# Decoding old states on four column groups, 96 stacked rows for new states, masked q k blocks, and VectorE's state updates ahead of the last head's normalisation

## The chip, the cores and the metric

The kernel runs on one core of a Trainium2 chip, with its five engines: TensorE (PE), VectorE (DVE), ScalarE (ACT), GpSimd (POOL) and SyncE (SP). The metric is the device time of one execution in microseconds (us); the median of three runs is given.

## The reference

One inference step of a decoder layer for a prompt of 256 tokens and eight decoded sequences of eight tokens each. A combined projection gives q, k, v, gates and pooling inputs; a gated linear attention (GLA) with four heads and a causal pooling are merged, projected, normalised, and go through a mixture of 32 experts. Only the linear attention is touched:

```python
def step(s, inp):
    qc, kc, vc, gc = inp
    b = jnp.cumsum(gc, axis=1)
    b_ref = b[:, C // 2:C // 2 + 1]
    a = jnp.einsum('bihd,bjhd->bhij', qc * jnp.exp(b - b_ref), kc * jnp.exp(b_ref - b))
    a = jnp.where(mask, a, 0.0)
    o = (jnp.einsum('bhij,bjhv->bihv', a, vc)
         + jnp.einsum('bihd,bhdv->bihv', qc * jnp.exp(b), s))
    b_last = b[:, -1]
    s = (jnp.exp(b_last)[..., None] * s
         + jnp.einsum('bjhd,bjhv->bhdv', kc * jnp.exp(b_last[:, None] - b), vc))
    return s, o
...
o = o * lax.rsqrt(jnp.mean(jnp.square(o), -1, keepdims=True) + RMS_EPS) * gla_norm_w.astype(f32)
o = o * jax.nn.silu(g.astype(f32).reshape(B, L, GLA_HEADS, GLA_DV))
```

The prompt is cut into four chunks of 64 tokens and starts from zero states; each decoded sequence is one chunk of eight tokens and starts from a state of its own, 128 x 256 for each head.

## The kernel before

All 320 tokens (256 of the prompt, then eight sequences of eight) stand in the free dimension of transposed products: `weights_times` (L777) makes 128 output channels for 320 tokens, as eight chunks of the contraction with three products each (the weights and the activations are split into a high and a low part of a narrower type). The weights come in units of 1 MB through a ring; ScalarE makes the high part of each unit (`high_part`, L1423) and VectorE the low part (`low_part`, L1756), two units ahead.

Every engine runs one program written out by hand; there is no scheduler. TensorE's products are numbered in `PRODUCTS` (L58): product n uses PSUM bank n mod 8, and `claim` waits until the reader of product n - 8 has freed it. So the table sets which reader a product waits for.

For each of the four heads TensorE does, in this order:

- the first gate product `("g", 2h)` with, ahead of each chunk, one product of `old_states(0)` (L902): the old state of one sequence (128 x 128 of it as weights) times that sequence's eight q columns, added up in the bank of the head's output `("o", h, 0)`;
- `("kv", h, half)` (L913): the prompt's k times v for each chunk of 64 tokens, on 64 rows of the array;
- the second gate product with `old_states(1)` in the same manner;
- the outputs: masked q k blocks times v (L924) and the prompt's states times q (L927); they wait for VectorE's state updates (`sp_ready`);
- the decode batch's new states `("kvs", h, i)` (L937): keys masked for each sequence (`klm`) times v, for each state one product with the high and one with the low part of v (`v_s`), over 128 rows that hold the high and the low part of the 64 keys;
- two products for the merging gate (`ga`), and the sum of squares of the output (`rms`, L945).

VectorE's program for a head (L1850 to L1904) is: masked keys (L1853), low part of v (L1858), the first gate's product with its sigmoid (`silu`, L1846) and a low half of later weights, the prompt's states in four steps (L1871, L1874), the second gate's product and a low half, the eight updates of the decode states (L1883), two low halves, and the normalisation of the head's output (L1895 to L1903), which waits for ScalarE's root of `rms` (L1509). ScalarE copies v (L1489), takes the sigmoids (L1493, L1503), squares and copies the outputs (L1499, L1500) and takes the root.

Ahead of the heads, the q k blocks `("a", t)` are made for whole tiles of 128 (or 64) tokens (L887) and copied under a mask by VectorE (L1832); `("kt", t)` are the transposed keys (L892), copied by ScalarE (L1478). GpSimd's queue loads the old states (`load_states`) and stores the new ones (L713, L715).

In the trace an fp32 product has two rows, here called passes (one of the narrower types has one); the rows of program order in the section on the change count products.

## Time and profile before

| | |
|---|---|
| median of three runs | 1241.62 us (1241.02 to 1241.89) |
| profiled execution | 1242.01 us, of which the span is 1240.1 us |
| TensorE busy | 1166.5 us (94% of the span) |
| VectorE, ScalarE busy | 468.0 us (38%), 253.9 us (20%) |
| heads | 77.3 to 180.0 us |
| mean granted clock | 0.972 |
| DMA | 453.50 MB, 366 GB/s over the span |

How to read it: up to some 330 us the products of the mixer and the router run, from then on the experts, whose weights (about 400 MB) come through the DMA engines. The chain of waits names, from the last instruction backwards, what each step waited for. In the timeline a row is one or more instructions of one line in a row, with start and length; a matmul's length holds its way through the array, so the distance of starts is what it costs in a stream.

### The profile page before, as it was taken

Reading aid. Unit: us, or ns where it says so; the run is one execution under the profiler, and the core shown is the slowest. Engines: PE = TensorE matmul, PEld = TensorE weight load, DVE = VectorE, ACT = ScalarE, POOL = GpSimd, SP = SyncE. Lnnn points to the kernel's source line nnn. Section 1 sums busy time; section 2 is a strip of 40 time slices with the busy share of each in tenths; the row PEclk is TensorE's granted clock in tenths of the full one; section 3 lists DMA queues with packets and bytes.
Section 4 is the critical chain, followed back from the end, with each engine's and each line's share of the span. In section 5 each row is a group of like instructions: output and inputs, shape, how many; then the busy total and the mean of one; then the engine's idle time right before and its main releaser. Section 6 shows DMA issues by size and latency. Waiting matters only on the chain.

```text
span 1240.1 us, 15129 instructions
## 1 busy us (share of the span) xinstructions
PE 1166.5 (94%) x6243; PEld 644.8 (52%) x6243; DVE 468.0 (38%) x810; ACT 253.9 (20%) x421; POOL 30.0 (2%) x48
## 2 busy tenths in 40 slices
PE   9999999999999998998998979989989799899995
PEld 7999999988544432343343324333433243343333
DVE  4676565665723231314132323223121313133226
ACT  4543444411201111111010111011101011111113
POOL 0000110200000000000000000000000000000001
PEclk9999999999999998999898989989989899899998
DMA  9725544691799999999999999999999999999995
GB/s 369 262 100 216 178 149 153 255 363 69 290 429 414 409 427 430 430 431 432 433 430 432 430 434 429 433 430 433 429 433 429 433 430 433 429 434 424 428 428 203
DMA packets 27242, 453.50 MB, mean 366 GB/s; under 512 B 3341, under 2 KB 3469, under 8 KB 8248
## 3 DMA queue, kind: packets, MB, share of 16 engines
q1 hardware_dynamic: 17424, 271.75, 53.0%
q10 hardware_dynamic: 5840, 167.91, 31.5%
q0 software_dynamic: 3936, 13.25, 3.2%
q8 instruction: 31, 0.51, 0.2%
q14 instruction: 11, 0.09, 0.0%
HBM read 446.70 MB, written 6.31 MB: 365 GB/s over the span
## 4 chain that ended last, share of the span: by engine, by line
PE 71%; DMA 22%; DVE 4%; ACT 1%; issue 1%; SPq 0%; DVEq 0%; ACTq 0%
PE bank L1169 29%; PE bank L1195 13%; DMA ring<-in_w_gu 13%; PE bank L788 12%; DMA arena<-in_w_gu 8%; PE bank L1219 3%; PE bank L1142 3%; PE bank L845 2%; PE bank L878 1%; DMA arena<-in_w_gk 1%; PE bank L1181 1%; PE bank L937 1%; PE bank L924 1%; PE bank L1278 1%; PE bank L857 1%
## 5 line engine op out<-in xcount | busy, mean ns | idle before, releaser
L1169 PE MATMUL bank<-ring,arena 128*64 128x512 f32 x1504 | 344.5, 613 | 37.2 <-DMA ring<-in_w_gu 37.1
L1169 PEld LDWEIGHTS bank<-ring,arena 128*64 128x64 f32 x1504 | 111.2, 141 | 247.4 <-issue 225.7
L788 PE MATMUL bank<-arena_r,ring_r 128*128 128x320 f32 x832 | 179.2, 316 | 0.0
L1195 PE MATMUL bank<-ring,arena 128*64 128x512 f32 x752 | 171.1, 597 | 0.0
L2168 DVE SCALAR_TENSOR_TENSOR arena_r<-bank,arena,arena_r 64x512 fp32r<-64x512 f32 x62 | 46.5, 750 | 271.5 <-ACT arena_r L1623 271.1
L1169 PE MATMUL bank<-arena 128*64 128x512 f32 x544 | 129.2, 629 | 18.2 <-DMA arena<-in_w_gu 18.2
L788 PEld LDWEIGHTS bank<-arena_r,ring_r 128*128 128x128 f32 x832 | 136.2, 188 | 1.3 <-issue 0.9
L2133 DVE COPY arena<-bank 128x512 f32<-128x512 f32 x32 | 22.1, 691 | 280.6 <-PE bank L1169 280.6
L1611 ACT ACTIVATE arena<-bank 128x512 f32<-128x512 f32 x32 | 19.1, 598 | 421.0 <-PE bank L1169 421.0
L1195 PEld LDWEIGHTS bank<-ring,arena 128*64 128x64 f32 x752 | 50.5, 137 | 92.7 <-issue 90.7
L1169 PEld LDWEIGHTS bank<-arena 128*64 128x64 f32 x544 | 39.2, 144 | 97.2 <-issue 77.8
L1756 DVE TENSOR_TENSOR ring_r<-ring,ring_r 128x1024 fp32r<-128x1024 f32 x55 | 66.6, 1222 | 50.7 <-ACT ring_r L1423 50.4
L2160 DVE TENSOR_TENSOR arena<-arena,bank 128x512 f32<-128x512 f32 (+1 forms) x90 | 58.0, 685 | 68.5 <-PE bank L1219 68.1
L788 PE MATMUL bank<-ring_r 128*128 128x320 f32 x272 | 83.5, 307 | 0.0
L1623 ACT ACTIVATE arena_r<-bank,arena 64x512 fp32r<-64x512 f32 x62 | 42.3, 682 | 105.7 <-PE bank L1195 105.3
L1423 ACT ACTIVATE ring_r<-ring 128x1024 fp32r<-128x1024 f32 x55 | 57.2, 1052 | 20.7 <-PE bank L788 19.3
L788 PEld LDWEIGHTS bank<-ring_r 128*128 128x128 f32 x272 | 51.2, 188 | 0.2
L1219 PE MATMUL bank<-arena_r 128*128 128x512 f32 x180 | 49.9, 412 | 0.0
L1195 PE MATMUL bank<-arena 128*64 128x512 f32 x224 | 49.3, 592 | 0.0
L2140 DVE TENSOR_TENSOR arena<-bank,arena 128x512 f32<-128x512 f32 x64 | 41.2, 686 | 15.3 <-PE bank L1184 14.6
L1142 PEld LDWEIGHTS bank<-arena_r 128*128 128x128 f32 x336 | 41.1, 191 | 11.4 <-issue 11.4
L1219 PEld LDWEIGHTS bank<-arena_r 128*128 128x128 f32 x180 | 31.4, 188 | 29.8 <-issue 24.3
(308 smaller groups left out, 968.4 us busy)
## 6 DMA issues: line engine op xcount, KB each, us to landing
ring<-in_w_gu SPq DMA_DIRECT2D x24, 4096.0 KB, 23.4
ring<-in_w_down ACTq DMA_DIRECT2D x15, 4096.0 KB, 24.2
ring<-in_w_gu ACTq DMA_DIRECT2D x15, 4096.0 KB, 32.1
ring<-in_w_gu SPq DMA_DIRECT2D x16, 2048.0 KB, 14.1
ring<-in_w_mix SPq DMA_DIRECT2D x31, 1024.0 KB, 5.3
arena<-in_w_gu SPq DMA_DIRECT2D x7, 4096.0 KB, 23.2
ring<-in_w_down SPq DMA_DIRECT2D x11, 2048.0 KB, 23.3
arena<-in_w_gu SPq DMA_DIRECT2D x10, 2048.0 KB, 12.4
```

Of the source, the lines that this page charges most:

```text
L788: last = mm(o[:, 0:NT], w[a][:, c, f0:f0 + 128], rhs[b][:, c, :], start=c == 0 and a + b == 0, stop=c == chunks - 1 and a == 1)
L845: last = mm(o[:, 0:256], acts[c][:, t0:t0 + 128], w[:, c, :], start=c == 0, stop=c == KC - 1)
L1142: last = mm(ex[6 + c // 2][:, (c % 2) * 256:(c % 2 + 1) * 256], h_parts[a][t][:, f0:f0 + 128], onehot[:, :, t, :], start=t == 0 and a == 0 ...
L1169: last = mm(ex[i][side * CAP:(side + 1) * CAP, :], xgt[:, 2 * j + c, block * CAP:(block + 1) * CAP], w[:, c, i * D + side * 512:i * D + (s ...
L1195: last = mm(ex[4][side * CAP:(side + 1) * CAP, :], actt[:, 4 * j + c, :], w[:, c, side * 512:(side + 1) * 512], start=j == 0 and c == 0, s ...
L1219: last = mm(ex[5 + i % 3][:, :], slot_t[of_quad][:, t0:t0 + 128], res_parts[a][:, half * 512:(half + 1) * 512], start=a == 0, stop=a == 1)
L1423: A(half_of(hi, half), half_of(raw, half), ACT.Copy).then_inc(high_ready, 1)
L1623: last = A(res_parts[0][p0:p0 + CAP, side * 512:(side + 1) * 512], ex[4][side * CAP:(side + 1) * CAP, :], ACT.Copy, scale=slot_w[p0:p0 + C ...
L1756: V.tensor_tensor(half_of(lo, half), half_of(raw, half), half_of(hi, half), ALU.subtract)\
L2140: V.tensor_tensor(dst.rearrange("p (h c) s -> p h c s", h=2), ex[2 + i][:, :].rearrange("p (c h s) -> p h c s", h=2, s=CAP), bias.broadcas ...
L2160: V.tensor_tensor(piece, piece, ex[5 + i % 3][128 - n:, :], ALU.add).then_inc(added, 1)
L2168: last = V.scalar_tensor_tensor(res_parts[1][p0:p0 + CAP, f0:f0 + 512], ex[4][side * CAP:(side + 1) * CAP, :], slot_w[p0:p0 + CAP, pair:pa ...
```

## The change

1. The old states of the decode batch. In place of the 16 small products between the chunks of both gate products there are, ahead of the first gate product, eight products with q as weights (32 columns: four sequences) and a state as the moving operand (256 columns). Four of them write to different 32 rows of one bank `("os", h)`, on four column groups of the array. Each group of 32 rows then holds the outputs of four sequences with that one state, of which eight rows are its own. ScalarE copies the bank (`old_out`, in the place of `sq`); four products with 32 columns of an identity (`own_rows`) between the chunks of the second gate product pick each state's own rows, turn them and add them into the head's output banks. Since `("os", h)` is new and the output banks are claimed later, the table and with it the banks and their waits change.
2. The decode batch's new states: the keys of 32 tokens stand on 96 rows (high, high, low part) against v (high, low, high part), so one product for each state takes the place of two. There is one such set of rows for each half of the batch (`klt_s`, `v_s`), and the mask has four columns in place of eight.
3. The q k blocks are made for 64 x 64 tokens, so the blocks that the mask would clear are not made, and VectorE copies all heads at once.
4. The prompt's state products alternate between the two halves of the array's rows.
5. VectorE makes the prompt's states right behind the low part of v; the normalisation of a head moves into the next head, between that head's two gate products.

On TensorE, at the start of head 1 (`L945`/`L958` is the sum of squares of head 0, `L788`/`L793` the gate product), before:

```order
L945 MATMUL bank<-arena 128x320 x2
L902 MATMUL bank<-arena 128x8
L788 MATMUL bank<-arena_r,ring_r 128x320
L788 MATMUL bank<-ring_r 128x320
L788 MATMUL bank<-arena_r,ring_r 128x320
```

and now:

```order
L958 MATMUL bank<-arena 128x320 x2
L907 MATMUL bank<-arena 32x256 x8
L793 MATMUL bank<-arena_r,ring_r 128x320
L793 MATMUL bank<-ring_r 128x320
L793 MATMUL bank<-arena_r,ring_r 128x320 x2
```

The product ahead of each chunk is gone, and the eight column-group products stand in a row ahead of the first chunk.

On VectorE, from the end of head 0 into head 1, before (normalisation, masked keys, low part of v, gate, low half, prompt states):

```order
L1895 RECIPROCAL arena<-arena 128x320
L1900 SCALAR_TENSOR_TENSOR arena<-arena 128x320 x2
L1903 TENSOR_TENSOR arena<-arena 128x640
L1853 TENSOR_TENSOR arena_r<-arena_r,arena 128x1024
L1858 TENSOR_TENSOR ring_r<-arena,ring_r 64x256 x2
L1846 TENSOR_TENSOR arena<-arena,bank 128x320
L1756 TENSOR_TENSOR ring_r<-ring,ring_r 128x8x128
L1871 COPY arena<-bank 128x256
L1874 SCALAR_TENSOR_TENSOR arena<-arena,bank 128x256 x3
```

and now (masked keys, low part of v, prompt states, gate, normalisation, gate, low halves):

```order
L1900 TENSOR_TENSOR arena_r<-arena_r 96x512
L1900 TENSOR_TENSOR arena_r<-ring_r,arena_r 96x512
L1906 TENSOR_TENSOR ring_r<-arena,ring_r 32x256
L1907 TENSOR_TENSOR ring_r<-arena,ring_r 32x256
L1916 COPY arena<-bank 128x256
L1919 SCALAR_TENSOR_TENSOR arena<-arena,bank 128x256 x3
L1880 TENSOR_TENSOR arena<-arena,bank 128x320
L1885 RECIPROCAL arena<-arena 128x320
L1890 SCALAR_TENSOR_TENSOR arena<-arena 128x320 x2
L1893 TENSOR_TENSOR arena<-arena 128x640
L1880 TENSOR_TENSOR arena<-arena,bank 128x320
L1783 TENSOR_TENSOR ring_r<-ring,ring_r 128x8x128 x2
```

The prompt states have moved ahead of the normalisation and of the first gate's product.

On ScalarE, at the same place (the root with its table, the copies of v, the gate's sigmoid with its table), before:

```order
L1509 ACT_TABLE_LOAD
L1509 ACTIVATE arena<-bank,arena 128x320
L1489 ACTIVATE ring_r<-arena 64x256 x2
L1493 ACT_TABLE_LOAD
L1493 ACTIVATE arena<-bank 128x320
```

and now:

```order
L1536 ACT_TABLE_LOAD
L1536 ACTIVATE arena<-bank,arena 128x320
L1508 ACTIVATE ring_r<-arena 64x512
L1510 ACTIVATE ring_r<-arena 32x256 x2
L1515 ACTIVATE arena<-bank 128x2x256
L1520 ACT_TABLE_LOAD
L1520 ACTIVATE arena<-bank 128x320
```

The copy of the old states' outputs (L1515) stands between the copies of v and the table of the sigmoid.

The diff, cut to its core:

```diff
@@ -60,7 +60,7 @@
             + [x for h in range(HEADS) for x in
-               [("o", h, 0), ("o", h, 1), ("g", 2 * h), ("kv", h, 0), ("kv", h, 1), ("g", 2 * h + 1)]
+               [("os", h), ("g", 2 * h), ("kv", h, 0), ("kv", h, 1), ("o", h, 0), ("o", h, 1), ("g", 2 * h + 1)]
                + [("kvs", h, i) for i in range(4)] + [("ga", 2 * h), ("ga", 2 * h + 1), ("rms", h)]]
@@ -116,7 +116,7 @@
-    put("bmask", p[:, None] % NS // L == np.arange(B))
+    put("bmask", p[:, None] % 32 // L == np.arange(4))
@@ -263,6 +264,8 @@
+        old_out = sq[:, :, 0:2 * 128].rearrange("p v (g n) -> p v g n", g=2)
+        own_rows = ar[:, CONST:CONST + 160].rearrange("p (j k) -> p j k", k=40)[:, :, 0:8]
@@ -782,8 +787,8 @@
-                    if between is not None:
-                        between(c)
+                    if between is not None and c % 2:
+                        between(c // 2)
@@ -884,7 +889,10 @@
                 for h in range(HEADS):
-                    last = mm(o[0:n, h * n:(h + 1) * n], ke[:, h, t0:t0 + n], qe[:, h, t0:t0 + n], start=True, stop=True)
+                    for p0 in range(0, n, C):
+                        at = h * n + p0
+                        last = mm(o[p0:p0 + C, at:at + C], ke[:, h, t0 + p0:t0 + p0 + C], qe[:, h, t0 + p0:t0 + p0 + C],
+                                  start=True, stop=True)
@@ -892,28 +900,35 @@
             for h in range(HEADS):
-                outs = [claim(("o", h, vc)) for vc in range(2)]
                 pe.wait_ge(ss_in[h], 16)
-
-                def old_states(vc):
-                    def one(b):
-
-                        s0 = NP + b * L
-                        mm(outs[vc][:, s0:s0 + L], ss_st[h % 2][:, b, vc * 128:(vc + 1) * 128],
-                           q[:, h, s0:s0 + L], start=b == 0, stop=False, skip_group_check=True)
-                    return one
-                weights_times("g", 2 * h, xt, between=old_states(0))
+                o = claim(("os", h))
+                for g in range(2):
+                    for j in range(4):
+                        last = mm(o[32 * j:32 * j + 32, g * DV:(g + 1) * DV], q[:, h, NP + 32 * g:NP + 32 * g + 32],
+                                  ss_st[h % 2][:, 4 * g + j, :], start=True, stop=True)
+                last.then_inc(full(("os", h))[0], 1)
+                weights_times("g", 2 * h, xt)
...
-                for half in range(2):
-                    o = claim(("kv", h, half))
-                    for c2 in range(2):
+                pair = [claim(("kv", h, half)) for half in range(2)]
+                for c2 in range(2):
+                    for half in range(2):
                         p0 = half * C
-                        last = mm(o[:, c2 * DV:(c2 + 1) * DV], klt[p0:p0 + C, c2, h * 128:(h + 1) * 128],
+                        last = mm(pair[half][:, c2 * DV:(c2 + 1) * DV], klt[p0:p0 + C, c2, h * 128:(h + 1) * 128],
                                   v[p0:p0 + C, c2, h * DV:(h + 1) * DV], start=True, stop=True)
-                    last.then_inc(full(("kv", h, half))[0], 1)
-                weights_times("g", 2 * h + 1, xt, between=old_states(1))
+                        if c2 == 1:
+                            last.then_inc(full(("kv", h, half))[0], 1)
+                outs = [claim(("o", h, vc)) for vc in range(2)]
+                pe.wait_ge(old_ready, h + 1)
+
+                def old_states(i):
+
+                    vc, g = divmod(i, 2)
+                    s0 = NP + 32 * g
+                    mm(outs[vc][:, s0:s0 + 32], old_out[:, vc, g, :], own_rows, start=g == 0, stop=False,
+                       skip_group_check=True)
+                weights_times("g", 2 * h + 1, xt, between=old_states)
@@ -925,17 +940,15 @@
                     for half in range(2):
-                        for a in range(2):
-                            last = mm(o[:, half * DV:(half + 1) * DV], klm[:, 2 * i + half, :], v_s[h % 2][:, a, :],
-                                      start=a == 0, stop=a == 1)
+                        last = mm(o[:, half * DV:(half + 1) * DV], klm[0:96, 2 * i + half, :], v_s[h % 2][0:96, i // 2, :],
+                                  start=True, stop=True)
@@ -1475,7 +1488,13 @@
-                A(klt[:, t, :] if t < 2 else klt_s[0:NS, :], bank(("kt", t))[0:n, :], ACT.Copy).then_inc(klt_ready, 1)
+                if t < 2:
+                    A(klt[:, t, :], bank(("kt", t))[0:n, :], ACT.Copy).then_inc(klt_ready, 1)
+                    continue
+                for g in range(2):
+                    for p0 in (0, 32):
+                        last = A(klt_s[g][p0:p0 + 32, :], bank(("kt", t))[32 * g:32 * g + 32, :], ACT.Copy)
+                last.then_inc(klt_ready, 1)
@@ -1485,9 +1504,17 @@
-                for p0 in (0, NS):
-                    last = A(v_s[h % 2][p0:p0 + NS, 0, :], v[0:NS, 2, h * DV:(h + 1) * DV], ACT.Copy)
+                own = v[0:NS, 2, h * DV:(h + 1) * DV]
+                A(v_s[h % 2][0:NS, :, :], own.unsqueeze(1).broadcast_to([NS, 2, DV]), ACT.Copy)
+                for g in range(2):
+                    last = A(v_s[h % 2][NS:NS + 32, g, :], own[32 * g:32 * g + 32, :], ACT.Copy)
                 last.then_inc(vs_high, 1)
+                act.wait_ge(*full(("os", h)))
+                if h:
+                    act.wait_ge(*full(("rms", h - 1)))
+                A(old_out, bank(("os", h))[:, :].rearrange("p (g v n) -> p v g n", g=2, v=2), ACT.Copy).then_inc(old_ready, 1)
+                act.wait_ge(old_ready, h + 1)
+                act.sem_inc(freed(("os", h)), 1)
@@ -1828,15 +1855,22 @@
-                for h in range(HEADS):
-                    last = V.copy_predicated(at_[0:n, t, h * n:(h + 1) * n], m, bank(("a", t))[0:n, h * n:(h + 1) * n])
+                for p0 in range(0, n, C):
+                    rows = slice(p0, p0 + C)
+                    dst, src = [x.rearrange("p (h i) -> p h i", h=HEADS)[:, :, p0:p0 + C]
+                                for x in (at_[rows, t, 0:HEADS * n], bank(("a", t))[rows, 0:HEADS * n])]
+                    last = V.copy_predicated(dst, m[rows, p0:p0 + C].unsqueeze(1).broadcast_to([C, HEADS, C]), src)
@@ -1845,22 +1879,33 @@
                 V.tensor_tensor(gs[:, i, :], gs[:, i, :], bank(("g", i))[:, 0:NT], ALU.mult)\
                     .then_inc(freed(("g", i)), 1)
-                low_after(("g", i))
+
+            def normalised(h):
+                dve.wait_ge(freed(("rms", h)), NO[("rms", h)] // 8 + 1)
+                link(V.reciprocal(rms, rms))
+                for vc in range(2):
+                    dve.wait_ge(freed(("o", h, vc)), NO[("o", h, vc)] // 8 + 1)
+                    i = 2 * h + vc
+                    dve.wait_ge(freed(("g", i)), NO[("g", i)] // 8 + 1)
+                    last = V.scalar_tensor_tensor(ot[:, i, :], ot[:, i, :], cols[:, 20 + vc:21 + vc], rms,
+                                                  ALU.mult, ALU.mult)
+                link(last)
+                V.tensor_tensor(ot[:, 2 * h:2 * h + 2, :], ot[:, 2 * h:2 * h + 2, :], gs[:, 2 * h:2 * h + 2, :],
+                                ALU.mult).then_inc(ot_ready, 1)
...
-                V.tensor_tensor(klm, klt_s[:, h * 128:(h + 1) * 128].unsqueeze(1).broadcast_to([128, B, DK]),
-                                cst("bmask").unsqueeze(2).broadcast_to([128, B, DK]), ALU.mult)\
-                    .then_inc(klm_ready, 1)
+                for g in range(2):
+                    last = V.tensor_tensor(klm[0:96, 4 * g:4 * g + 4, :],
+                                           klt_s[g][0:96, h * 128:(h + 1) * 128].unsqueeze(1).broadcast_to([96, 4, DK]),
+                                           group_mask.unsqueeze(2).broadcast_to([96, 4, DK]), ALU.mult)
+                last.then_inc(klm_ready, 1)
                 dve.wait_ge(vs_high, h + 1)
...
+                own, parted = v[0:NS, 2, h * DV:(h + 1) * DV], v_s[h % 2]
+                V.tensor_tensor(parted[32:64, 0, :], own[0:32, :], parted[0:32, 0, :], ALU.subtract)
+                last = V.tensor_tensor(parted[0:32, 1, :], own[32:64, :], parted[32:64, 1, :], ALU.subtract)
                 last.then_inc(vs_ready, 1)
-                if h == 0:
-                    low_after(("v", 3, 2))
-                silu(2 * h)
                 if h >= 2:
                     dve.wait_ge(stored_p, 16 * (h - 1))
@@ -1876,7 +1921,14 @@
+                silu(2 * h)
+                if h == 0:
+                    low_after(("v", 3, 2))
+                else:
+                    normalised(h - 1)
                 silu(2 * h + 1)
+                for i in (2 * h, 2 * h + 1):
+                    low_after(("g", i))
                 dve.wait_ge(*full(("kvs", h, 3)))
@@ -1890,18 +1942,7 @@
-                dve.wait_ge(freed(("rms", h)), NO[("rms", h)] // 8 + 1)
-                link(V.reciprocal(rms, rms))
...
+            normalised(HEADS - 1)
```

## Rows read from the trace of the kernel before

**Rows 1.** The chain that ended last, share of the span by engine.

```profile
PE 71%; DMA 22%; DVE 4%; ACT 1%; issue 1%; SPq 0%; DVEq 0%; ACTq 0%
```

**Rows 2.** Window of head 2: us, busy of PE, PEld, DVE, ACT, POOL; clock; DMA.

```profile
128.28:154.00 25.72, 25.55 (x181) 24.04 (x180) 16.66 (x25) 11.05 (x18) 2.35 (x3) 1.00 0.51 169
```

**Rows 3.** Timeline of TensorE in head 2: start us, length us, line, operation.

```profile
130.28 0.28 PE L902 MATMUL bank<-arena 128*128 128x8 f32 x2
...
132.94 0.28 PE L902 MATMUL bank<-arena 128*128 128x8 f32 x2
...
133.69 1.14 PE L913 MATMUL bank<-arena 64*128 64x256 f32 x8
134.76 0.39 PE L902 MATMUL bank<-arena 128*128 128x8 f32 x2
...
140.03 0.31 PE L788 MATMUL bank<-arena_r,ring_r 128*128 128x320 f32 x1
140.51 1.07 PE L924 MATMUL bank<-arena 128*128 128x128 f32 x6 [0.17 <-DVE arena L1874]
...
143.88 2.16 PE L937 MATMUL bank<-ring_r,arena_r 128*128 128x256 f32 x16
145.87 0.31 PE L788 MATMUL bank<-arena_r,ring_r 128*128 128x320 f32 x1
...
152.93 1.24 PE L945 MATMUL bank<-arena 128*128 128x320 f32 x4
```

**Rows 4.** Short windows, line L1278 alone: length, PE busy (instructions in flight), clock, DMA.

```profile
1217.38:1217.42 0.04, 0.01 (x2) 1.00 2.23 922
...
1217.58:1217.62 0.04, 0.04 (x2) 1.00 0.49 205
1217.62:1217.66 0.04, 0.04 (x4) 1.00 1.73 717
```

**Rows 5.** Timeline of ScalarE, ahead of the heads and at head 3's start.

```profile
77.61 0.59 ACT L1478 ACTIVATE arena_r<-bank 64x512 fp32r<-64x512 f32 x1
...
155.91 0.53 ACT L1509 ACTIVATE arena<-bank,arena 128x320 f32<-128x320 f32 x1
156.34 0.83 ACT L1489 ACTIVATE ring_r<-arena 64x256 fp32r<-64x256 f32 x2
```

**Rows 6.** Timeline of VectorE, heads 2 and 3.

```profile
136.74 0.49 DVE L1846 TENSOR_TENSOR arena<-arena,bank 128x320 f32<-128x320 f32 x1
137.15 1.22 DVE L1756 TENSOR_TENSOR ring_r<-ring,ring_r 128x1024 fp32r<-128x1024 f32 x1
138.28 0.42 DVE L1871 COPY arena<-bank 128x256 f32<-128x256 f32 x1
138.80 1.65 DVE L1874 SCALAR_TENSOR_TENSOR arena<-arena,bank 128x256 f32<-128x256 f32 x3
...
146.08 3.22 DVE L1883 SCALAR_TENSOR_TENSOR arena<-arena,bank 128x256 f32<-128x256 f32 x8 [3.06 <-PE bank L937]
...
156.47 2.15 DVE L1895 RECIPROCAL arena<-arena 128x320 f32<-128x320 f32 x1 [0.61 <-ACT arena L1509]
...
160.45 1.22 DVE L1853 TENSOR_TENSOR arena_r<-arena_r,arena 128x1024 fp32r<-128x1024 f32 x1
```

**Rows 7.** TensorE by line and shape: count | busy us, mean ns | idle before.

```profile
L857 PE MATMUL bank<-ring,arena 128*64 128x256 f32 x64 | 7.1, 381 | 0.0
...
L887 PE MATMUL bank<-arena 128*128 128x128 f32 x16 | 1.9, 275 | 0.0
...
L887 PE MATMUL bank<-arena 128*64 128x64 f32 x8 | 0.7, 228 | 0.0
```

**Rows 8.** Windows between the mixer and the experts; columns as in rows 2.

```profile
280.00:290.00 10.00, 9.73 (x52) 8.46 (x50) 2.35 (x5) 0.48 (x2) 0.00 (x0) 1.00 0.00 2
...
340.00:350.00 10.00, 10.00 (x49) 3.36 (x47) 0.97 (x2) 0.00 (x0) 0.00 (x0) 1.00 1.01 433
```

More of the change, by code:

```diff
@@ L249, in build @@
         o_parts = (reg_r(VR, 8 * NT, 8), reg_r(OT, 8 * NT, 8))
+        group_mask = ar_r[0:96, CONST + CST["bmask"][0]:CONST + CST["bmask"][0] + 4]
         pg = (reg_r(QR, 4 * NT, 4), reg_r(KLT, 4 * NT, 4))
@@ L395, in build @@
         sq_ready = sem("sq_ready")
+        old_ready = sem("old_ready")
         ot_ready = sem("ot_ready")
@@ L927, in _ @@
                         last = mm(o[:, c * C:(c + 1) * C], sp_st[:, h % 2, c - 1, vc * 128:(vc + 1) * 128],
-                                  q[:, h, c * C:(c + 1) * C], start=False, stop=c == NP // C - 1,
-                                  skip_group_check=True)
+                                  q[:, h, c * C:(c + 1) * C], start=False, stop=c == NP // C - 1, skip_group_check=True)
                     last.then_inc(full(("o", h, vc))[0], 1)
@@ L1838, in _ @@
             dve.wait_ge(*full(("kt", 2)))
-            V.tensor_tensor(klt_s[NS:, :], bank(("kt", 2))[0:NS, :], klt_s[0:NS, :], ALU.subtract).then_inc(kls_ready, 1)
+            V.tensor_copy(group_mask, cst("bmask", p=96))
+            for g in range(2):
+                rows = slice(32 * g, 32 * g + 32)
+                last = V.tensor_tensor(klt_s[g][NS:NS + 32, :], bank(("kt", 2))[rows, :], klt_s[g][rows, :], ALU.subtract)
+            last.then_inc(kls_ready, 1)
             dve.wait_ge(kls_ready, 1)
```

18 lines of the change are left out of this document (4 added, 14 removed).

## The prediction

> **What bounds the kernel now.** I read the chain of waits first: 71% of the span is TensorE's work and 22% transfers [rows 1]. The windows show two different stages. [...] In the expert stage it is the other way round, DMA share 1.01 at 340 to 350 us, but between the two, at 280 to 290 us, the DMA share is 0.00 while TensorE is busy for 9.73 of 10 us [rows 8]: the expert weights wait for TensorE's products, so the stream that bounds the second stage starts when TensorE lets it. A shorter head stage should move everything behind it by the same amount. So I price the heads on TensorE's queue, then look for a new wait.
>
> **The change part by part.** All times are from the profiled execution (1242.01 us, span 1240.1 us), which stands 0.39 us above the median of 1241.62.
>
> Old states. A 128x8 product between two chunks of a gate product appears as two passes (an fp32 product always has two rows in the trace). A chunk of three 128x320 products takes 0.665 us with one (130.28 to 132.94, four chunks) and 0.441 us without (145.87 to 152.93, 16 chunks) [rows 3]: 0.224 us each, though it moves only eight columns, since the 128-column weights are loaded twice. Sixteen leave each head: -3.58 us. Four of 128x32 come back between chunks; they too load 128 columns twice, and I charge the same 0.22 each: +0.90. (Below: 24 more columns cost nothing beside the load; above: 0.3 each, another 0.3 a head.)
>
> Ahead of the first gate product stand eight new products, 32x256, two on each of four column groups. No row of before has 32 columns of weights. A 256-column pass occupies its group for about 0.22 us: in the last expert's output (64 columns of weights, two column groups) the trace has two passes in flight from 1217.38, still two at 1217.62, then four, the second pair beside the draining first [rows 4]. In program order the first product's two passes stand one behind the other on one group, and the second product's on the other; that two begin together and four are in flight afterwards says that each group has its own order. The state product of a prompt half (L913) says the same for row groups: four products, eight passes, from 133.60 (the end of the chunk that starts at 132.94) to 134.76, 1.16 us [rows 3], where eight in a row would need 8 x 0.22 = 1.76. Its four passes per group are 0.88 us, so 0.28 us go into entering and leaving the divided array. The new products also have four passes per group: 0.88 + 0.28, and 0.1 for two more groups that start later: **+1.25 us a head**. The ends are 1.1 (no later start) and 16 x 0.22 + 0.28 = 3.8 (no two beside each other).
>
> New states of the decode batch. 16 single-pass products (143.88 to 145.87, 1.99 us) become eight of the same 128 weight columns and 256 moving columns [rows 3]; 96 rows in place of 128 change neither. -1.0 us a head. The prompt states' products only alternate between the halves: between 0 and the 0.28 us of entering and leaving; I take -0.05 a head.
>
> Masked q k blocks, once for all heads. Before: 16 passes of 128x128 in 1.9 us and eight of 64x64 in 0.7 us [rows 7]. Now 40 passes of 64x64. At the row's 0.09 each that is 3.5 us (+0.9); 32 of them alternate between two column groups, and if these run side by side, as for the sample rows' output product (64 passes of 256 columns in 7.1 us, 0.11 each, half of a lone pass) [rows 7], they take 32 x 0.045 + 0.7 = 2.1. I take -0.5, and keep +0.9 as the end above and 40 x 0.045 = 1.8 (-0.8) below.
>
> VectorE's order. The last 128x320 product of a head's gates starts at 140.03 and should be followed 0.15 us later; the next instruction starts at 140.51, released by VectorE's state update L1874 [rows 3]. That is 0.33 us in each of heads 1 to 3: -1.0 us. The cause stands in VectorE's rows: the last head's normalisation (156.47 to 160.45) comes ahead of the masked keys, and a gate's product and a low half (0.49 and 1.22 us) ahead of the states [rows 6]. Now the states come first. **What is late next?** I count from a head's start (154.0) with the new work. TensorE: column groups to 1.25, gate product (eight chunks) to 4.8, prompt states to 5.9, second gate product with its four insertions to 10.4, outputs (140.51 to 143.88 before) to 13.8, new states to 14.8. VectorE: the states run 5.9 to 8.1 (138.28 to 140.45 before [rows 6]), 2.3 us ahead of their reader. Behind them one gate product, the normalisation (4.0), the other gate product and two low halves end at about 15.4, so the eight decode updates (3.22 us [rows 6]) start 0.6 us behind their products and end at 18.6. The banks that they free are wanted by the next head, which starts at about 22.9: covered by some 4 us; without that cover, the 4.0 us of normalisation would stand on TensorE's path in each head.
>
> The added wait. TensorE's second gate product, and behind it on its queue all the rest of the head, now waits for ScalarE's copy of the old outputs. ScalarE starts the root of the last head's norm 1.91 us into a head and is free at 2.34 [rows 5]; then come three copies of v (0.59 and twice 0.42) to 3.8 and the 128x512 copy, 0.59 by the nearest row, to 4.4. TensorE asks at 5.9: 1.5 us of cover, so nothing. SyncE and GpSimd keep their orders; the states' stores follow VectorE's and have a whole head before the next load is wanted. In head 0 two low halves for the first sigmoid gate move behind the prompt states as well; their reader stands behind the new states, some 4 us later. Smaller copies (four of 32x512, two halves of the masked keys, five masked copies for twelve) lie on engines that are busy for 11 and 17 us of a 25.7 us head [rows 2].
>
> Sum: four heads at -3.58 + 0.90 + 1.25 - 1.0 - 0.05 = -2.48 are -9.9; the waits -1.0; the q k blocks -0.5: -11.4 us, 1230.6 for the profiled execution and **1230.2 us for the median**.
>
> **The rivals.** (a) Two at a time: passes start in program order, so that a product's second pass waits for its first and holds back the next group; then only the second pass of one product and the first of the next run together. The column groups cost 16 x 0.11 + 0.28 = 2.04 us, 0.8 a head more, and the q k blocks gain nothing: -7.7, 1233.9 us. Against it stand the pairs that start together [rows 4] and the 1.16 us; for it, that no row has four groups. [...]
> (b) No overlap of 32-column groups at all: 3.8 us a head, 2.55 more: -1.2 and the q k blocks at +0.9 in place of -0.5: about 1241.8, no change.
> (c) Slower: each change of column group empties the array, as entering and leaving it does. Eight products of 0.44 us and 0.28 for each are 5.8 us a head, 4.5 more: +6.6 us, 1248 us. It decides from 4.1 us a head on, where the sum is zero. The pairs of [rows 4] alternate between groups without a gap, which speaks against it.
> (d) Swallowed: the head stage shortens, but the expert stream does not start sooner, and the time stays at 1241.6. For it: DMA share 1.01 over most of the run; against: the 0.00 just ahead [rows 8].
> (e) ScalarE's copy is more than 1.5 us later than counted; each further us costs 4 us in all. 1234 to 1238.
>
> **How the numbers follow.** Forecast 0.69, (a) 0.15, (b) 0.03, (c) 0.03, (d) 0.05, (e) 0.05. The forecast's own bounds are, below, 0.15 a head for the column groups, 0.23 a head for the prompt states and 0.3 once for the q k blocks, -1.8 in all (1228.4), and above 0.3 a head for the insertions and 1.4 once for the q k blocks (1232.8). Reaching over (a) with its q k end of +0.9 (1234.8) gives 1228.4 to 1235.0, and leaves out (b), (c), (d) and most of (e), some 0.15. Faster by over 0.2% (2.5 us, about what a measurement of this kernel can tell from no change): forecast, (a) and (e), 0.89; within: (b) and (d), 0.08; slower: (c), 0.03.
>
> **What would show it.** Heads 1 to 3 of 22.9 us in place of 25.72; the first column-group pass and the gate product behind it 1.25 us apart, with eight passes in flight (2.0 and three or four in flight for (a), 3.8 for (b)); no idle TensorE ahead of the outputs and none ahead of the second gate product; new states in 1.0 us; the q k blocks in 2.1 us; the first expert load earlier by the whole gain. I am wrong if four column groups do not run beside each other, if ScalarE comes late, or if the gain of the heads is not found again at the first expert product.

## The result and the profile after

The changed kernel takes **1227.97 us** (median of four runs, 1227.50 to 1228.75); the kernel before, beside it, 1241.76 us (1241.02 to 1242.79). The ratio is 0.989, 95% interval 0.9878 to 0.9902. The prediction was 1230.2 us in a range of 1228.4 to 1235.0: the direction is as forecast, the gain is 13.8 us where some 11.4 were expected, and the time lies 0.43 us below the range. The profiled execution took 1228.34 us.

Two windows answer to [rows 2] and [rows 8] (columns as there). The first is head 2, the second a piece of the expert stage, 13 us earlier than the one shown of before.

```profile
121.79:144.48 22.69, 22.69 (x165) 20.56 (x164) 16.55 (x26) 12.40 (x20) 2.36 (x3) 1.00 0.56 191
...
327.00:337.00 10.00, 10.00 (x49) 3.36 (x47) 0.98 (x2) 0.00 (x0) 0.00 (x0) 1.00 1.01 431
```

A head is 22.69 us long in place of 25.72 and TensorE is busy in all of it; the expert stage looks as it did, DMA share 1.01 and TensorE full. The chain of waits shows the parts of head 1 (start us, length us, engine, line, count of instructions). Ahead of it stand, in a fence of its own, the q k blocks in the chain of the kernel before:

```profile
73.62 2.39 PE bank L887 x24
```

```profile
73.47 1.54 PE bank L894 x40
...
99.17 1.00 PE bank L907 x16
100.17 3.69 PE bank L793 x24
103.86 1.06 PE bank L918 x8
...
112.79 1.00 PE bank L950 x8
113.79 6.99 PE bank L793 x48
120.78 1.08 PE bank L958 x4
```

L907 is the burst on four column groups (1.00 us in every head), L793 the gate products (the 48 behind the new states are the products "ga" of a head, called its pair of merge gates below), L918 the prompt states (L913 in [rows 3]), L950 the new decode states (L937 in [rows 3]), L958 the sums for the norm. The short windows of L907 alone, read as [rows 4], show how many passes are in flight:

```profile
99.18:99.22 0.04, 0.04 (x4) 1.00 0.78 205
...
99.62:99.66 0.04, 0.04 (x8) 1.00 0.90 205
100.02:100.06 0.04, 0.04 (x4) 1.00 0.00 0
```

Four begin together, eight are in flight while the next four enter behind the draining ones, and the last four end together: four groups side by side from the first to the last.

The waits that the prediction worried about, in the timelines of ScalarE, VectorE and TensorE (read as [rows 5], [rows 6] and [rows 3]):

```profile
101.97 0.84 ACT L1510 ACTIVATE ring_r<-arena 32x256 fp32r<-32x256 f32 x2
102.84 0.60 ACT L1515 ACTIVATE arena<-bank 128x512 f32<-128x512 f32 x1
```

```profile
105.48 1.65 DVE L1919 SCALAR_TENSOR_TENSOR arena<-arena,bank 128x256 f32<-128x256 f32 x3
...
107.85 2.15 DVE L1885 RECIPROCAL arena<-arena 128x320 f32<-128x320 f32 x1
...
114.49 3.22 DVE L1935 SCALAR_TENSOR_TENSOR arena<-arena,bank 128x256 f32<-128x256 f32 x8
```

```profile
109.20 0.30 PE L793 MATMUL bank<-arena_r,ring_r 128*128 128x320 f32 x1
109.34 0.97 PE L939 MATMUL bank<-arena 128*128 128x128 f32 x6
```

ScalarE's copy of the old outputs ends at 103.44; TensorE asks for it at 104.92, when the prompt states are through. VectorE's states end at 107.13, and the outputs start at 109.34 with no wait in the row, 0.14 us behind the start of the last gate product. The normalisation comes behind the states, and the decode updates start 0.70 us behind their products (113.79).

**A better yardstick than the median.** From the first expert product to the end of the span the traces of this study take between 918.5 and 920.9 us, one trace of each kernel, in no order that follows what was edited in the heads. So effects below 1 us are read from the stretch ahead of it: from the first product of the second k group (L826, in the changed kernel L831) to the first expert product (L1169, L1182), both starts taken from the chain of waits (before, then after):

```profile
23.41 2.35 PE bank L826 x16
...
319.91 3.65 PE bank L1169 x16
```

```profile
23.38 2.34 PE bank L831 x16
...
306.91 3.65 PE bank L1182 x16
```

Before: 319.91 - 23.41 = 296.50 us. After: 306.91 - 23.38 = 283.53 us, 12.97 less. The other 0.7 us of the profiled difference lie in the expert stage (919.5 in place of 920.2), within that spread.

### The profile page after: what moved, and what is told of

Its sections match the earlier page's. It is cut to its first block, busy times and chain, and to the rows that moved or that the text cites. A ratio compares the mean times of both kernels' runs of the same rounds, so it can differ in the third digit from the quotient of the medians.

```text
span 1226.4 us, 15058 instructions
## 1 busy us (share of the span) xinstructions
PE 1153.3 (94%) x6195; PEld 627.1 (51%) x6195; DVE 468.4 (38%) x809; ACT 261.1 (21%) x432; POOL 30.0 (2%) x48
## 4 chain that ended last, share of the span: by engine, by line
PE 70%; DMA 27%; DVE 2%; issue 1%; ACT 1%; SPq 0%; DVEq 0%; ACTq 0%
PE bank L1182 26%; DMA ring<-in_w_gu 20%; PE bank L793 13%; PE bank L1208 12%; PE bank L1232 3%; DMA arena<-in_w_gu 3%; PE bank L1155 3%; DMA ring<-in_w_last 3%; PE bank L850 2%; PE bank L883 1%; DMA arena<-in_w_gk 1%; PE bank L862 1%; PE bank L939 1%; PE bank L1165 1%; PE bank L942 1%
## 5 line engine op out<-in xcount | busy, mean ns | idle before, releaser
L1182 PE MATMUL bank<-ring,arena 128*64 128x512 f32 x1504 | 345.6, 614 | 35.7 <-DMA ring<-in_w_gu 35.7
L1182 PEld LDWEIGHTS bank<-ring,arena 128*64 128x64 f32 x1504 | 110.9, 141 | 247.4 <-issue 222.4
L793 PE MATMUL bank<-arena_r,ring_r 128*128 128x320 f32 x832 | 169.4, 312 | 1.5 <-DVE ring_r L1783 1.5
L1182 PE MATMUL bank<-arena 128*64 128x512 f32 x544 | 128.7, 627 | 17.7 <-DMA arena<-in_w_gu 17.7
L793 PEld LDWEIGHTS bank<-arena_r,ring_r 128*128 128x128 f32 x832 | 134.2, 188 | 5.8 <-issue 3.8
L1182 PEld LDWEIGHTS bank<-arena 128*64 128x64 f32 x544 | 39.1, 144 | 96.4 <-issue 77.0
L793 PE MATMUL bank<-ring_r 128*128 128x320 f32 x272 | 83.4, 307 | 0.0
L793 PEld LDWEIGHTS bank<-ring_r 128*128 128x128 f32 x272 | 51.2, 188 | 0.2
L1155 PEld LDWEIGHTS bank<-arena_r 128*128 128x128 f32 x336 | 41.1, 191 | 11.4 <-issue 11.4
```

The costliest lines, as they stand in the source:

```text
L793: last = mm(o[:, 0:NT], w[a][:, c, f0:f0 + 128], rhs[b][:, c, :], start=c == 0 and a + b == 0, stop=c == chunks - 1 and a == 1)
L1155: last = mm(ex[6 + c // 2][:, (c % 2) * 256:(c % 2 + 1) * 256], h_parts[a][t][:, f0:f0 + 128], onehot[:, :, t, :], start=t == 0 and a == 0 ...
L1182: last = mm(ex[i][side * CAP:(side + 1) * CAP, :], xgt[:, 2 * j + c, block * CAP:(block + 1) * CAP], w[:, c, i * D + side * 512:i * D + (s ...
```

## The experiments

All kernels below share one edit in the expert stage: ScalarE copies the slot weights of an expert pair in one copy of two columns.

| kernel | median us (range) | stretch us |
|---|---|---|
| b0: the kernel before | 1241.49 (1240.90 to 1242.43) | 296.54 |
| b_pad: ring tensor moved | 1240.10 (1239.25 to 1241.24) | 295.61 |
| p_dve: VectorE's order alone | 1239.76 (1238.91 to 1240.33) | 295.13 |
| p_qk: q k blocks alone | 1241.72 (1240.37 to 1242.64) | 296.23 |
| a0: the changed kernel | 1228.23 (1227.27 to 1230.33) | 283.53 |
| a_pad: ring tensor moved back | 1229.23 (1228.53 to 1230.32) | 284.58 |
| a_first: ring ahead of the arena | 1229.69 (1227.66 to 1230.43) | 284.40 |
| os_order: burst group by group | 1228.13 (1227.42 to 1228.90) | 283.62 |
| os_double: burst issued twice | 1231.06 (1230.55 to 1234.97) | 287.00 |
| qk_order: q k blocks group by group | 1228.43 (1228.11 to 1231.19) | 283.76 |
| u_norm: normalisation back ahead | 1229.81 (1228.87 to 1230.60) | 285.44 |
| u_dve: VectorE's old order | 1251.81 (1250.29 to 1253.34) | 306.71 |

### Where an unpriced microsecond came from: the address of the ring

The profile after had a puzzle: 320-column products that the change does not touch were shorter. The pair of merge gates (48 products) took 6.99 us in place of 7.05, and the 288 products behind the last head 42.13 in place of 42.26. The table of constants had shrunk by four words, and with it the arena, from 28050 to 28046 words; the ring tensor is allocated behind the arena, and so had moved.

Theory: the address. Rivals: run to run, or the PSUM banks, which all moved by some places because the list of products has one more for each head.

> The changed kernel with one common edit that all the following kernels share, before-like ones too: in the expert stage ScalarE copies the slot weights of an expert pair in one copy of two columns instead of two copies of one column. That stage waits for transfers, so the edit should cost nothing: 1228 us, 13.8 us less than the kernel before, heads of 22.7 us, q k blocks 1.5 us. If the copy stood on a path that matters the time would differ from 1228 by more than 1 us.

> The kernel before with the common edit of the slot weights' copy. It should stand at 1241.7 us, the same as the kernel before, within 0.5 us.

The ring back at its old address in the changed kernel (a_pad):

```diff
-ARENA = MISC + 48
+ARENA = MISC + 48 + 4
```

> [...] Theory 'placement': the 1.0 to 1.5 us that the head edits do not account for come from the ring's new address, which makes the 320-column products read from it about 1.3 ns shorter each (1104 of them): the time rises by 1.0 to 1.5 us over the changed kernel, and a pair of merge gates (48 products) takes 7.06 us instead of 6.99. Rival 'run to run': no difference above 0.3 us, and the pair stays at 6.99. Second rival 'banks': the speed goes by which PSUM banks the products land in, which this edit leaves alone: no difference either.

The ring at its new address in the kernel before (b_pad):

```diff
-ARENA = MISC + 48
+ARENA = MISC + 44
...
-        idxf = reg(MISC + 22, 8)
-        sm = reg(MISC + 30, 3 * TOPK, 3)
-        rsum = reg(MISC + 42, 3)
-        rstd2 = reg(MISC + 45, 3)
+        idxf = reg(MISC + 18, 8)
+        sm = reg(MISC + 26, 3 * TOPK, 3)
+        rsum = reg(MISC + 38, 3)
+        rstd2 = reg(MISC + 41, 3)
```

> [...] Theory 'placement': 1.0 to 1.5 us less than the kernel before, with a pair of merge gates in 6.99 us instead of 7.06. Rivals 'run to run' and 'banks': the same time as the kernel before within 0.3 us.

The chain of waits of b0, b_pad, a0 and a_pad in turn, a pair of merge gates and the 288 products of each:

```profile
171.43 7.05 PE bank L788 x48
...
179.55 42.26 PE bank L788 x288
```

```profile
171.12 6.99 PE bank L788 x48
...
179.18 42.13 PE bank L788 x288
```

```profile
158.85 6.99 PE bank L793 x48
...
166.92 42.13 PE bank L793 x288
```

```profile
160.06 7.05 PE bank L793 x48
...
168.19 42.26 PE bank L793 x288
```

In these lines the durations go with the address in both programs, and not with the program or its banks. (Over all four heads the pairs take 7.05 to 7.07 us in b0, 7.05 in a_pad and 6.99 to 7.00 in b_pad and a0. The address is not all: p_dve below has the old one, and its pairs take 7.03.) The stretch moves by -0.93 us in the kernel before and by +1.05 in the changed one, the medians by -1.4 and +1.0. The common edit stands in the expert stage, behind the stretch; the medians show no cost of it (1228.23 beside 1227.97 for the changed kernel, 1241.49 beside 1241.76 for the one before). So about 1 us of the gain belongs to four words of a table and to nothing that the change is about.

Which property of the address counts? The two tensors change places (their second views, ring_r and ar_r, with them):

```diff
-        ar = ctx.enter_context(nc.sbuf_tensor("arena", [128, ARENA], f32))
         ring = ctx.enter_context(nc.sbuf_tensor("ring", [128, MORE_AT, UNIT], f32))
+        ar = ctx.enter_context(nc.sbuf_tensor("arena", [128, ARENA], f32))
```

> [...] Rival 'it is the distance between ring and arena': a pair at 7.05 us and 1229.2.

```profile
159.53 7.04 PE bank L794 x48
...
167.64 42.24 PE bank L794 x288
```

With the ring ahead of the arena the pair takes 7.04 us, nearly the 7.05 of the longer arena, and the stretch is 0.87 us longer than in a0. The rival of the distance between ring and arena expected 7.05 us and 1229.2 (measured 1229.69) and is near, but no second distance was tried. What the rule is stays open; that placement is worth 1 us here is shown.

### Do the column groups run by themselves?

Rival (a) of the prediction has passes starting in program order. That is told apart by issuing both products of a group one behind the other: the same work, but now a group's queued product stands ahead of the next group's first.

```diff
-                for g in range(2):
-                    for j in range(4):
+                for j in range(4):
+                    for g in range(2):
```

> The changed kernel with the eight old-state products of a head issued group by group: both products of column group 0, then both of group 1, and so on, instead of one product on each group in turn twice. The work is the same. Theory 'each column group has a queue of its own': the burst stays at 1.0 us and the time at 1228. Rival 'products start in program order': a group's second product waits for its first and holds back the next group: with products as the unit 4 x 0.44 + 0.44 = 2.2 us a burst, +1.2 a head, 1233; with single passes as the unit 3 x 0.66 + 0.88 = 2.9 us, +1.9 a head, about 1236.

The chain of os_order, and short windows of its L907:

```profile
99.07 1.02 PE bank L907 x16
```

```profile
99.02:99.04 0.02, 0.02 (x4) 1.00 2.90 819
...
99.24:99.28 0.04, 0.04 (x8) 1.00 0.52 102
```

1.02 us in place of 1.00, and four passes in flight within 0.04 us of the first start at 99.00, although the first four in program order belong to one group, where they start 0.215 us apart (below): passes of other groups overtook them. With starts in program order, as in rival (a), this burst would take 2.2 us or more, an estimate at 0.22 us a pass; the starts of this trace are not in that order.

How far does this go? The q k blocks were put in the same form, with eight passes of one group ahead of the next group's first.

```diff
-                for h in range(HEADS):
-                    for p0 in range(0, n, C):
+                for p0 in range(0, n, C):
+                    for h in range(HEADS):
```

> The changed kernel with the q k blocks of a prompt tile issued column group by column group (four heads on the first group, then four on the second) instead of alternating. Theory 'each column group has a queue of its own, and eight passes on one do not hold back the other': 1.54 us unchanged. Rival 'what is issued ahead is limited, so that the second group starts only when most of the first is through': up to twice the 1.0 us of the 32 prompt passes, 2.0 to 2.6 us in all, and 1229.

Chain and short windows of L894 in qk_order:

```profile
73.29 1.76 PE bank L894 x40
```

```profile
73.40:73.44 0.04, 0.04 (x3) 1.00 0.00 0
...
73.64:73.68 0.04, 0.04 (x8) 1.00 0.00 0
```

1.76 us, between the two theories and nearer to the first: 0.11 us more for each of the two prompt tiles. The count climbs slowly (three in flight 0.2 us after the first start at 73.22, eight only at 0.4, where a0 has eight at 0.2), so the second group started late, 0.29 us after the first (73.51), but it did not wait for the first to finish. Alternating groups, as the change does it, is the better order for these blocks, by 0.2 us; the medians (1228.43 and 1228.23) do not tell them apart.

What in the burst is fixed, and what is streaming?

```diff
-                for g in range(2):
+                for g in (0, 1, 0, 1):
```

> The changed kernel with each of the eight old-state products of a head issued twice (same operands, same place in the bank): four column groups with eight passes each instead of four. It splits the burst's 1.0 us into streaming and entering or leaving. Theory 'four groups side by side': 4 more passes of 0.22 us per group, burst 1.88 us, +0.88 a head, 1231.7. Rival 'the 1.0 us is shared by all passes at 0.0625 each and nothing is fixed': 2.0 us, 1232.2. [...]

```profile
99.64 1.86 PE bank L907 x32
```

Sixteen more passes cost 0.86 us, four on each of four groups at 0.215; 0.14 us are fixed. The stretch grows by 3.47 us (0.87 a head), the median by 2.8. Theory one holds in the trace; the shared price of 0.0625 for a pass, without a fixed part, would be 2.0.

### What VectorE's order is worth

First the new order alone in the kernel before (p_dve, the diff), then the old order alone in the changed kernel (u_dve, the same with + and - exchanged).

```diff
+            def normalised(h):
...
-                silu(2 * h)
                 if h >= 2:
                     dve.wait_ge(stored_p, 16 * (h - 1))
...
+                silu(2 * h)
+                if h == 0:
+                    low_after(("v", 3, 2))
+                else:
+                    normalised(h - 1)
                 silu(2 * h + 1)
+                for i in (2 * h, 2 * h + 1):
+                    low_after(("g", i))
...
```

> The kernel before with VectorE's new order alone. By the prediction's step it removes the 0.33 us ahead of the outputs in heads 1 to 3: 1.0 us less than the kernel before, about 1240.5, and no idle time of TensorE ahead of the outputs. Rival: a later step of VectorE becomes late (decode updates behind the normalisation, banks freed too late), and the time stays at 1241.5 or rises.

The stretch is 1.41 us shorter, the median 1.7, and TensorE waits for nothing in the heads. The chain of p_dve around head 1 (102.47 to 127.72, 25.25 us) is also the cleanest "before" for TensorE's own part, since no wait of VectorE is in it:

```profile
101.39 1.08 PE bank L945 x4
107.78 1.07 PE bank L913 x8
...
117.64 1.96 PE bank L937 x16
119.61 7.03 PE bank L788 x48
126.64 1.08 PE bank L945 x4
```

and a_pad (same address of the ring as p_dve), head 1 from 99.69 to 122.52, 22.83 us:

```profile
99.69 1.00 PE bank L907 x16
100.69 3.73 PE bank L793 x24
104.42 1.06 PE bank L918 x8
...
113.39 1.00 PE bank L950 x8
114.39 7.05 PE bank L793 x48
```

Now the old order in the changed kernel:

> The changed kernel with VectorE's order of before put back (normalisation of the last head, one gate's product and a low half ahead of the prompt states); TensorE's and ScalarE's parts stay changed. Theory 'the shorter head needs the order': in the kernel before, the prompt states end 12.17 us into a head by this order, and the changed TensorE asks for them 10.25 us into a head, so TensorE waits 1.9 us in each of heads 1 to 3: +5.7 us, about 1234. Rival 'first-order price': the order is worth the 0.33 us a head by which VectorE was late before, +1.0 us, about 1229.

It takes 1251.81 us, **23.6 us more** than a0 where 5.7 were expected, and 0.84% more than the kernel before (ratio 1.0084, interval 1.0068 to 1.0099): without VectorE's part the change loses. The waits of TensorE in the heads (us in total, times, longest), the timeline of head 1, and windows of TensorE from the end of its wait on (length, busy, granted clock, DMA):

```profile
PE bank L939 <- DVE arena L1922: 8.3, 4, 2.6
```

```profile
117.09 1.07 PE L939 MATMUL bank<-arena 128*128 128x128 f32 x6 [1.90 <-DVE arena L1922]
```

```profile
117.09:118.82 1.73, 1.73 (x13) 1.00 1.01 426
118.82:125.60 6.78, 6.78 (x30) 0.51 0.13 53
125.60:133.00 7.40, 7.40 (x54) 0.99 0.49 152
```

The wait of 1.90 us in head 1 is the 1.9 expected. What was not expected: head 0 waits too (2.6 us, where low halves for the values and the gate stand ahead of the states), and in every head the granted clock falls behind the wait. In head 1 TensorE resumes at 117.09 at full clock, falls to half (0.50 from 118.95 to 125.75), and is back at about 125.8. In the window of 6.78 us at 0.51 it does 3.46 us of work at full speed, 3.3 us lost: more than the wait. In heads 0, 2 and 3 the clock falls 2.5, 1.2 and 0.6 us after work resumes, for 6.8, 6.8 and 10.2 us. The granted clock of the four heads is 0.88, 0.88, 0.88 and 0.82 in windows of 28.99, 28.31, 28.30 and 28.82 us; (1 - clock) times length gives 15.5 us, and with 8.3 us of waits 23.8, against 23.2 in the stretch.

Is it the length of the wait or any wait? Only the normalisation goes back:

```diff
             for h in range(HEADS):
                 if h:
+                    normalised(h - 1)
                     dve.wait_ge(*full(("kvs", h - 1, 3)))
...
-                else:
-                    normalised(h - 1)
```

> The changed kernel with only the last head's normalisation put back ahead of the masked keys and the prompt states on VectorE; the gates' products and low halves stay behind the states. In the kernel with the whole old order TensorE waited 1.90 us in each of heads 1 to 3, with VectorE's copy of the first state starting 2.2 us ahead of the outputs; without the gate product (0.4 us) and the low half (1.14 us) ahead of it the wait should be about 0.35 us in each of heads 1 to 3, as long as the 0.33 us of the kernel before. Theory 'a short wait costs its length, a long one the clock as well': the granted clock stays at 1.00 through the heads, as in the kernel before, and the time rises by 3 x 0.46 = 1.4 us, to 1229.6. Rival 'any wait of the denser head lowers the clock': a granted clock near 0.88 per head as with the whole old order, and some 4 us more in each of three heads, about 1241.

Timeline of head 1 in u_norm, and the window of that head (columns as in [rows 2]):

```profile
109.44 1.07 PE L939 MATMUL bank<-arena 128*128 128x128 f32 x6 [0.25 <-DVE arena L1919]
```

```profile
98.87:122.07 23.20, 22.95 (x168) 20.57 (x172) 16.62 (x26) 12.39 (x20) 2.35 (x3) 1.00 0.57 187
```

Waits of 0.25, 0.25 and 0.6 us in heads 1 to 3 leave the clock at 1.00, and the heads are 23.20, 23.19 and 23.57 us long against 22.69: the first theory holds (1229.8, expected 1229.6). In head 1 the wait costs 0.26 us more than the idle time in its row: the outputs start 0.55 us behind the last gate product in place of 0.14, which is 0.16 more than that idle time, and the first six passes behind the wait are 0.1 slower (1.07 us against 0.97). No wait between 0.6 and 1.9 us was run in the heads. Far ahead of them TensorE waits for a low half of the weights, 1.23 us up to 15.80 in a0 and 1.49 up to 16.11 in the changed kernel, and its clock stays at 1.00 in all windows from there to 43 us.

### The q k blocks alone

```diff
-                    last = mm(o[0:n, h * n:(h + 1) * n], ke[:, h, t0:t0 + n], qe[:, h, t0:t0 + n], start=True, stop=True)
+                    for p0 in range(0, n, C):
+                        at = h * n + p0
+                        last = mm(o[p0:p0 + C, at:at + C], ke[:, h, t0 + p0:t0 + p0 + C], qe[:, h, t0 + p0:t0 + p0 + C],
+                                  start=True, stop=True)
...
-                for h in range(HEADS):
-                    last = V.copy_predicated(at_[0:n, t, h * n:(h + 1) * n], m, bank(("a", t))[0:n, h * n:(h + 1) * n])
+                for p0 in range(0, n, C):
```

> The kernel before with the masked q k blocks alone (TensorE's 40 passes of 64x64 and VectorE's five masked copies). The prediction's step gives 0.5 us less than the kernel before; the changed kernel's chain of waits (1.54 us in place of 2.39) says 0.85 us less. Rival: the blocks' gain is lost in the wait for something else ahead of the first head (keys transposed, masked copies) and the time stays at 1241.5.

The median does not move (1241.72 against 1241.49), the stretch by -0.31 us, although the block itself is 0.85 us shorter. The timelines of TensorE and VectorE show a wait that takes 0.30 us of the rest:

```profile
77.20 0.36 PE L905 MATMUL bank<-arena 128*128 128x8 f32 x2 [0.30 <-DVEq L1841]
```

```profile
74.69 2.31 DVE L1837 COPY_PREDICATED arena<-arena,bank 64x256 f32<-64x256 int32 x5
```

L1841 frees the banks of the q k blocks when VectorE's masked copies are through at 77.00. In the old list of products the first gate product of head 0 takes the first of these banks, so a TensorE that comes 0.85 us earlier waits for it. In the changed list an old-state product stands ahead of that gate product, the banks move on by one, and the first to want one of them is the first prompt state, after 1.00 + 3.69 us of other work: there is no wait. So the edit is worth 0.3 us alone; in company it should be worth the 0.85 of the block, though no run takes it out of the changed kernel.

## Why the prediction was right and where it was wrong

**What bounds the time: right.** TensorE was busy for 25.55 of a head's 25.72 us [rows 2], and what left its queue left the time: the head stage is 12.97 us shorter, and the first expert product comes 13.0 us earlier (306.91 in place of 319.91); rival (d), the swallowed gain, is out.

**Old states: the sum held by two errors that cancel.** From a head's start to the prompt states the burst and the gate product were priced at 1.25 - 8 x 0.224 = -0.54 us; p_dve and a_pad give (1.00 + 3.73) - 5.31 = -0.58. But the burst's price was too high by 0.25: the step "0.28 us go into entering and leaving the divided array", with "0.1 for two more groups that start later", measured 0.14 in os_double. The 0.22 us of a pass holds: in the kernel before, the pairs of L1278 begin at 1217.41, 1217.63, 1217.84 and 1218.06 us, 0.216 apart, and L845's 128x256 passes, one at a time on the whole array, have the same distance (275.16, 275.38, 275.59). The 1.16 us taken for L913 held 0.09 that is not its own (1.07 in the chain); of the rest, the distance of starts is 0.10 longer behind the first pair (133.69 to 134.01) and 0.10 behind the last (134.44 to 134.76). In the burst these are 0.02 (99.10 to 99.34) and 0.11 (99.77 to 100.10), and four groups start together. And without its eight insertions the gate product takes 3.73 us, not 5.31 - 1.79 = 3.52, so one was worth 0.20 here and not 0.224. By the distance of starts (0.147 us from one 320-column product to the next, in rows of 0.31) a chunk in mid-product is shorter by the priced 0.22 (0.664 us in p_dve, 0.443 in a_pad), but the first chunk behind the burst takes 0.55 in a_pad; the other 0.1 is not traced to one place. The 128x8 product has two weight loads of 128x128 in the trace of before, 0.19 us each (128 for the 64 products of L902); a 128x32 one has two as well, and in a_pad lengthens its pair of chunks by the same 0.22 (105.95 to 107.06, 1.11 us with two chunks of 0.443). The second product with four in place of eight and the outputs behind it: -0.88 (7.91 in place of 8.79), priced -0.89.

**New states** -0.96 (priced -1.0), **alternating prompt states** -0.01 (priced -0.05): in the kernel before, the two halves already began 0.013 us apart (133.690 and 133.703 in head 2), although four passes of the first stood ahead of the second's in program order, so there was little to win, and that trace already spoke against rival (a). TensorE's part of a head is 2.42 us shorter, priced 2.48. No run has the old states or the new states alone; these shares are read from the chains of p_dve and a_pad.

**VectorE's wait: mis-sized.** Priced at 0.33 us a head, -1.0; alone it is -1.41, 0.47 a head. The count of idle time left out the slower passes behind the wait. What would be late next was read right, 0.70 us at the decode updates for a counted 0.6, without cost. What the step did not see is that the order is worth 1.4 us only in the kernel before; in the denser head its absence costs 23 us. The prediction's own figures held the 1.9 us wait, nearly: states at 12.17 us into a head by the old order, wanted at 10.4. The clock it did not price.

**The added wait** on ScalarE's copy: 1.48 us of cover (104.92 - 103.44), counted 1.5. Rival (e) is out.

**The q k blocks: mis-sized.** The step "they take 32 x 0.045 + 0.7 = 2.1. I take -0.5" measured 1.54 us, -0.85, near the bound of -0.8 and just outside it. The row's 0.09 is busy time, not the distance of starts: in the trace of the changed kernel the 32 alternating passes take 0.98 us for the step's 1.44, and the eight others, 0.06 apart, 0.47 for its 0.7.

**Rivals (a), (b), (c)** all rested on groups that hold one another back; 1.00 us, and 1.02 in the bad order, excludes them.

**Why the time fell below the range: a term left out, two too small.** The head's small errors add up to +0.2 us; VectorE -0.4, the q k blocks -0.35 and the ring's address -1.0 take the forecast's -11.4 to -12.9, and the stretch shows -12.97. VectorE and the q k blocks are terms of the sum that were too small; with them the time would be 1229.7. The address was not in the sum at all: the line of the diff that cuts a table of constants to four columns moves no instruction, and the step put it at nothing without a reason; a_pad and b_pad measured 1.05 and 0.93 us in the stretch. That gives 1228.7. With the ring at its old address the changed kernel takes 1229.23 us (a_pad), inside the range. The last 0.7 us lie, in the profiled pair, in the expert stage, whose spread of some 2 us from trace to trace the range did not hold either; no run gives them a cause.

## What to carry to other kernels

Price a reordering in the kernel that it will stand in, not in the one it is taken out of: VectorE's order was worth 1.4 us alone and 23 us under the shorter head, and the q k blocks 0.3 us alone where their own length fell by 0.85. When TensorE is made denser, count again what each of its waits then lasts, and remember that waits of 1.9 to 2.6 us cost more in granted clock here (15.5 us) than in idle time (8.3 us). And when unchanged instructions change their duration, look for what moved in memory before believing in noise.

## What the runs showed of the hardware that was not expected

- Passes on different column groups start out of program order: four within 0.04 us although three more of the first group stood ahead of the other groups', 1.02 us against 1.00 (os_order). With eight passes of one group ahead the second group started 0.29 us late, +0.11 us a tile (qk_order).
- A 320-column product with a weight or low half of x in the ring is 0.5 to 1.3 ns longer or shorter by four words more or less in the arena ahead of the ring (48 products in 6.99 or 7.05 us, 288 in 42.13 or 42.26, in two programs): 0.93 and 1.05 us of the stretch.
- Four waits of 1.9 to 2.6 us in a full TensorE stage were each followed, 0.6 to 2.5 us after work resumed, by 6.8 to 10.2 us at half the clock (0.50 in u_dve's windows 91.65 to 98.45, 118.95 to 125.75, 146.26 to 153.06 and 173.57 to 183.80); behind waits of 0.25 and 0.6 us in the same place it stayed at 1.00 (u_norm).
